# One transformer step: the turn into its second layer reordered, with the tile work shared out anew

### What does this kernel compute?

```
for l in range(2):
    sh, sc, gt = adaln(cond, w_ada[l], b_ada[l])   # one set for context, one for latent tokens
    h = y * (1.0 + sc) + sh
    o = even_mixer(h) if l == 0 else odd_mixer(h)
    y = layernorm(ALPHA * y + gt * o, ln_g[l], ln_b[l])

def odd_mixer(h, w_in, conv_w, conv_b, ln_g, ln_b, w_out):
    a, b, g = jnp.split(h @ w_in, 3, axis=-1)
    u = a * jax.nn.sigmoid(b)
    u = dwconv(u, conv_w) + conv_b
    u = jax.nn.silu(layernorm(u, ln_g, ln_b))
    return (u * jax.nn.silu(g)) @ w_out
```

### Which lines change?

Five edits, all but the last in the turn: ScalarE makes `w_hi` of slabs 2 and 3 ahead of the last square and the root; tile 0 is modulated into `full[0]` in SBUF in place of a PSUM bank; of tiles 3, 5, 7, 9, 11, 13 and 15 ScalarE makes the context part as well, and there, as on tile 0, it starts its latent part when the tile is scaled; VectorE's `w_lo` of slab 4 moves from tile 12 to tile 13; the two memsets of `up` move from in front of the moments to the third quarter of the output projection.

```diff
+CONTEXT_BY_ACT = (3, 5, 7, 9, 11, 13, 15)
+LOW_IN_RAMP = 13
...
+        def made_of(t):
+            return made[t % 3] if t else full[0][:]
+
+        def context_by_dve(t):
+            return t - sum(n < t for n in CONTEXT_BY_ACT)
...
                             if t == KD - 2:
                                 act.activation(rstd[:, T - 1:T], ones[:, 0:1], ACT.Sqrt)
+                                split_high(ODD, 0, 1)
...
             root(0, rstd_col, var_col)
-            split_high(ODD, 0, 1)
             for t in range(KD):
-                act.wait_ge(context_ready, t + 1)
-                act.activation(made[t % 3][:, TC:T], x[:, t, TC:T], ACT.Identity,
+                if t and t not in CONTEXT_BY_ACT:
+                    act.wait_ge(context_ready, context_by_dve(t) + 1)
+                else:
+                    act.wait_ge(scaled, t + 1)
+                if t >= 3:
+                    act.wait_ge(h_ready, KD + t - 2)
+                act.activation(made_of(t)[:, TC:T], x[:, t, TC:T], ACT.Identity,
                                bias=mod_next[:, 1, t, 1:2], scale=mod_next[:, 0, t, 1:2]).then_inc(full_ready, 1)
+                if t in CONTEXT_BY_ACT:
+                    act.activation(made_of(t)[:, 0:TC], x[:, t, 0:TC], ACT.Identity,
+                                   bias=mod_next[:, 1, t, 0:1], scale=mod_next[:, 0, t, 0:1]).then_inc(context_by_act, 1)
+                    act.wait_ge(context_by_act, CONTEXT_BY_ACT.index(t) + 1)
+                else:
+                    act.wait_ge(context_ready, context_by_dve(t) + 1)
                 act.wait_ge(full_ready, KD + t + 1)
-                act.activation(h_hi[:, t, :], made[t % 3], ACT.Copy).then_inc(top_ready, 1)
+                act.activation(h_hi[:, t, :], made_of(t), ACT.Copy).then_inc(top_ready, 1)
...
+                        if i == 2 and pair == 0:
+                            dve.wait_ge(kv_stored, 32 * HEADS)
+                            for e in range(2):
+                                step(dve.memset(up[e][:], 0.0))
...
-                    dve.tensor_scalar(made[t % 3][:, 0:TC], x[:, t, 0:TC], mod_next[:, 0, t, 0:1],
-                                      mod_next[:, 1, t, 0:1], ALU.mult, ALU.add).then_inc(context_ready, 1)
+                    if t not in CONTEXT_BY_ACT:
+                        if t >= 3:
+                            dve.wait_ge(h_ready, KD + t - 2)
+                        dve.tensor_scalar(made_of(t)[:, 0:TC], x[:, t, 0:TC], mod_next[:, 0, t, 0:1],
+                                          mod_next[:, 1, t, 0:1], ALU.mult, ALU.add).then_inc(context_ready, 1)
                     if t == 0:
                         center(1)
                     else:
                         input_low(1, t - 1)
-                    if t == 12:
+                    if t == LOW_IN_RAMP:
...
-            dve.wait_ge(kv_stored, 32 * HEADS)
-            for e in range(2):
-                step(dve.memset(up[e][:], 0.0))
             token_moments(0)
```

More of the change, by code:

```diff
@@ L428, in program @@
             sem(n) for n in ("u_ready", "pivot_ready", "pivot_applied", "energy_ready"))
-        mean_taken, mean_known, context_ready = sem("mean_taken"), sem("mean_known"), sem("context_ready")
+        mean_taken, mean_known = sem("mean_taken"), sem("mean_known")
+        context_ready, context_by_act = sem("context_ready"), sem("context_by_act")
         inv_var_ready, rstd_ready = sem("inv_var_ready"), sem("rstd_ready")
@@ L1109, in input_low @@
                 if layer:
-                    dve.wait_ge(context_ready, t + 1)
-                dve.tensor_tensor(h_lo[:, t, :], made[t % 3] if layer else full[t % 2][:], h_hi[:, t, :].bitcast(F32),
+                    dve.wait_ge(*((context_by_act, CONTEXT_BY_ACT.index(t) + 1) if t in CONTEXT_BY_ACT else
+                                  (context_ready, context_by_dve(t) + 1)))
+                dve.tensor_tensor(h_lo[:, t, :], made_of(t) if layer else full[t % 2][:], h_hi[:, t, :].bitcast(F32),
                                   ALU.subtract).then_inc(h_ready, 1)
@@ L1464, in normalise_input @@
                     dve.wait_ge(scaled, t + 1)
-                    if t >= 3:
-                        dve.wait_ge(h_ready, KD + t - 2)
-                    dve.tensor_scalar(made[t % 3][:, 0:TC], x[:, t, 0:TC], mod_next[:, 0, t, 0:1],
-                                      mod_next[:, 1, t, 0:1], ALU.mult, ALU.add).then_inc(context_ready, 1)
+                    if t not in CONTEXT_BY_ACT:
[3 more added lines that the diff above has]
+                                          mod_next[:, 1, t, 0:1], ALU.mult, ALU.add).then_inc(context_ready, 1)
                     if t == 0:
```

### What does the profiler show before the change?

The page is one execution under the profiler, slowest core; times in us unless marked ns, Lnnn a source line. Parts: engine busy times, 40 slices in busy tenths (PEclk is TensorE's granted clock), DMA queues, the critical chain, the costliest instruction groups (busy, mean ns, idle before and its releaser), DMA issues.

```text
span 2557.1 us, 39609 instructions
## 1 busy us (share of the span) xinstructions
PE 2509.1 (98%) x14119; PEld 2418.0 (95%) x14119; DVE 1962.3 (77%) x3390; ACT 930.6 (36%) x1227; POOL 899.7 (35%) x594
## 2 busy tenths in 40 slices
PE   6999999999999999999999999999999999999997
PEld 3699999999999999999999999999999999998886
DVE  3488898889888889889632389999999999574224
ACT  1233333333333333334322354433333333373222
POOL 0111111110011111111344566666666666572334
PEclk8999999999999999999999999999999999999999
DMA  9985665555565555564544434334434433464443
GB/s 389 346 226 180 200 200 197 183 194 196 193 208 196 187 191 194 195 201 154 164 140 136 140 111 133 122 129 137 135 129 132 135 130 131 163 218 159 141 162 103
DMA packets 134395, 446.17 MB, mean 174 GB/s; under 512 B 16832, under 2 KB 27360, under 8 KB 134160
## 3 DMA queue, kind: packets, MB, share of 16 engines
q1 hardware_dynamic: 115872, 409.23, 46.6%
q0 software_dynamic: 7328, 18.71, 3.7%
q10 hardware_dynamic: 11088, 16.80, 2.0%
HBM read 427.23 MB, written 15.19 MB: 173 GB/s over the span
## 4 chain that ended last, share of the span: by engine, by line
PE 92%; DVE 3%; DMA 3%; issue 1%; ACT 0%; SPq 0%; POOL 0%; DVEq 0%; ACTq 0%; POOLq 0%
PE bank L552 26%; PE bank L554 26%; PE bank L553 26%; PE bank L689 3%; PE bank L688 3%; PE bank L690 3%; DMA map<-in_w_ada_dram 3%; PE bank L651 1%; PE bank L568 1%; DVE w_lo L446 1%; DMA raw<-in_w_ada_dram 1%; DVE vk L1268 0%; DVE part L1173 0%; DVE probT L1290 0%; DVE o_lo L1317 0%
## 5 line engine op out<-in xcount | busy, mean ns | idle before, releaser
L552 PE MATMUL bank<-h_hi,w_hi 128*128 128x384 f32 x3543 | 1192.9, 337 | 4.0 <-DVE h_lo L1111 2.1
L554 PE MATMUL bank<-h_hi,w_lo 128*128 128x384 f32 x3543 | 1184.6, 334 | 0.0
L553 PE MATMUL bank<-h_lo,w_hi 128*128 128x384 f32 x3543 | 1184.2, 334 | 0.0
L825 ACT ACTIVATE w_hi<-raw 128x1024 fp32r<-128x1024 f32 x572 | 595.8, 1058 | 880.3 <-PE bank L554 436.8
L446 POOL TENSOR_TENSOR w_lo<-raw,w_hi 128x1024 fp32r<-128x1024 f32 x247 | 597.4, 2435 | 565.2 <-ACT w_hi L825 563.1
L552 PEld LDWEIGHTS bank<-h_hi,w_hi 128*128 128x128 f32 x3543 | 665.4, 188 | 21.6 <-issue 13.4
L553 PEld LDWEIGHTS bank<-h_lo,w_hi 128*128 128x128 f32 x3543 | 665.6, 188 | 0.6
L554 PEld LDWEIGHTS bank<-h_hi,w_lo 128*128 128x128 f32 x3543 | 665.3, 188 | 0.0
L446 DVE TENSOR_TENSOR w_lo<-raw,w_hi 128x1024 fp32r<-128x1024 f32 x325 | 396.8, 1237 | 299.6 <-ACT w_hi L825 287.6
L1584 DVE SCALAR_TENSOR_TENSOR bank<-up,cw,bank 128x399 f32<-128x399 f32 x896 | 487.0, 627 | 0.0
L1173 DVE SCALAR_TENSOR_TENSOR part<-raw,cond,part 128x512 f32<-128x512 f32 x450 | 308.4, 747 | 35.0 <-DMA raw<-in_w_ada_dram 35.0
(11 more groups left out here) (216 smaller groups left out, 1944.8 us busy)
## 6 DMA issues: line engine op xcount, KB each, us to landing
raw<-in_w_in_even_dram SPq DMA_DIRECT2D x256, 512.0 KB, 4.2
raw<-in_w_in_odd_dram SPq DMA_DIRECT2D x192, 512.0 KB, 3.3
raw<-in_w_ada_dram SPq DMA_DIRECT2D x120, 512.0 KB, 4.1
map<-in_w_ada_dram SPq DMA_DIRECT2D x64, 512.0 KB, 13.6
raw<-in_w_out_even_dram SPq DMA_DIRECT2D x64, 512.0 KB, 3.8
raw<-in_w_out_odd_dram SPq DMA_DIRECT2D x64, 512.0 KB, 3.3
gates<-sg ACTq DMA_DIRECT2D x32, 192.0 KB, 2.2
lg<-gates ACTq DMA_DIRECT2D x32, 192.0 KB, 3.7
```

What stands on the lines that cost most here:

```text
L552: pe.matmul(out, w_hi[slot][:, t, :], hi[:, kk, :], start=(kk == 0), stop=False)
L553: pe.matmul(out, w_hi[slot][:, t, :], lo[:, kk, :], start=False, stop=False)
L554: mm = pe.matmul(out, w_lo[slot][:, t, :], hi[:, kk, :], start=False, stop=last)
L825: act.activation(w_hi[mine][:], raw[slot][:], ACT.Copy).then_inc(hi_ready, 1)
```

### How fast was the old version?

| | |
|---|---|
| median of 3 runs | 2561.93 us (2561.92 to 2562.80) |
| profiled execution | 2558.66 us |
| its span in the trace | 2557.1 us |
| TensorE busy | 2509.1 us (98%) |
| VectorE, ScalarE, GpSimd busy | 77%, 36%, 35% |

### Faster or slower?

The edit hardly moved the run time (+0.15%).

| | before | changed |
|---|---|---|
| median of 22 runs each | 2558.91 us (2558.11 to 2562.80) | 2563.80 us (2560.17 to 2565.84) |
| profiled execution | 2558.66 us | 2560.17 us |

The ratio is 1.0015 (95% interval 1.0009 to 1.0020), which is +3.8 us (2.3 to 5.1): slower, by less than 0.2%; the two medians of the table lie 4.9 us apart. The profiled execution of the changed kernel was the shortest of its 22, a warning that its trace need not show all that the others pay.

The account below looks back on a forecast made before the run. TensorE's work plus its idling at head, turn and tail bounds the kernel. Terms +1.54, -0.35, -0.4 and +1.3 give +2.1 us on a base of 2561.93: 2564.0 us, range 2560.8 to 2566.5.

Parts of the forecast that it names:

- The mean's square held: At the moments, GpSimd's earlier low half of slab 2 blocks VectorE's square of the mean: +1.54 us on the root.
- Tile 0 in SBUF: At tile 0, context part and low half wait for GpSimd's centrings, but tile 2's wait goes: -0.35 us in sum.
- Seven context parts: From tile 2 to tile 12, a pair of tiles takes 2.64 us, not 2.74: about 0.4 us gained.
- Slab 4 behind tile 12, held by slab 5: At the turn's end, VectorE's low half waits for GpSimd's; TensorE starts slab 4 +2.05 us late, +1.3 without the hold.
- Memsets: Moved from a place where VectorE waits anyway to one with idleness right after: worth 0, costs 0.
- The clock's second fall: TensorE, idle about 4 of 5 us before slab 4, drops to half clock again: +5.5 us in all, 2567.4; 15 in 100.
- rival D: TensorE's clock falls to half again around slab 4's start: +5.5 us, 2567.4; 15 in 100.
- The signs named in advance: Trace marks in the turn: square 1.5 to 2 us, slab 4's low half about 1.9, clock 1.00 from 1473.

Follow-up runs that it names:

- experiment 2: Changed kernel, but the mean is also written to PSUM and its square takes one input from there: 2561.27 us, ratio 1.0008.
- Experiment 11: Changed kernel with tile 0 in a PSUM bank again, the rest of the change kept: 2561.80 us, ratio 1.0012.
- experiment 4: Kernel before with only the high halves of slabs 2 and 3 moved ahead of the last square: 2560.12 us, ratio 1.0004.
- experiment 7: Kernel before run again without an edit, for a second profile: 2559.50 us, ratio 1.0002.
- experiment 12: Kernel before with only the two memsets moved: 2559.14 us, ratio 1.0000.
- experiment 5: Changed kernel, but VectorE makes slab 4's low half at tile 12 again, ahead of that tile's low half: 2560.53 us, ratio 1.0008.
- experiment 9: Changed kernel with twelve spare TensorE products, six ahead of each wait for tile 12 and slab 4: 2561.40 us, ratio 1.0007.
- experiment 1: Changed kernel run again without an edit, for a second profile and its spread: 2563.46 us, ratio 1.0013.
- experiment 3: Changed kernel, but ScalarE makes the high halves of slabs 2 and 3 behind the root again: 2564.78 us, ratio 1.0017.
- experiment 8: Changed kernel with one square input and tile 0 in PSUM, and slab 4's low half at tile 12 again: 2559.66 us, ratio 0.9999.

### Why was the prediction right, and where it was not?

**The turn, step by step**, from VectorE's last read:

| point | before | changed | difference | forecast |
|---|---|---|---|---|
| variance (L1438, L1463) starts | 2.65 | 4.17 | +1.52 | +1.54 |
| tile 0 scaled | 3.89 | 5.77 | +1.88 | +1.54 |
| tile 2 scaled | 7.71 | 8.87 | +1.16 | +1.2 |
| tile 12 scaled | 21.39 | 22.60 | +1.21 | +0.8 |
| TensorE takes tile 12 | 25.86 | 27.03 | +1.17 | +0.8 |
| slab 4's first product | 26.50 | 28.87 | +2.37 | +2.05 |

- *The mean's square held*: right in mechanism and size; 2.04 us, and gone with the second SBUF input (experiment 2).
- *Tile 0 in SBUF*: right in sum, for partly other reasons. The root's spreading took 0.90 us in place of 0.54 (TensorE's first row above), since the clock was already at half (0.50 in 1464 and 1465); that I had not foreseen. The context part was not held: it began 0.16 us before the end of GpSimd's first centring and took 0.34, where I had 0.7. The low half was held 0.27. Experiment 11 prices the part at 0.3.
- *Seven context parts*: the step that failed. I had a pair of tiles at 2.64 us. It takes 2.74 (1471.59 to 1474.33), as long as before. Most of the missing 0.1 us is ScalarE's spacing from latent part to copy on the tiles whose context part VectorE makes: 0.66 us and not 0.59.

```profile
1472.62 0.57 ACT L1000 ACTIVATE bank<-x,mod_next 128x256 f32<-128x256 f32 x1 [0.23 <-DVE bank L1493]
1473.28 0.49 ACT L1009 ACTIVATE h_hi<-bank 128x384 fp32r<-128x384 f32 x1
```

  The change put a second semaphore wait between these two. Behind tile 0 the spacing is 0.65 to 0.66 in every profile with that code and 0.59 to 0.61 in the four of the kernel before, with or without a part of the change (before, experiments 4, 7 and 12). No experiment takes this wait away by itself.

  The 0.4 us that I booked as a gain is missing from the sum, and is nearly all of the difference between +2.05 and +2.37.
- *Slab 4 behind tile 12, held by slab 5*: right; 1.92 us, TensorE's new wait 1.05, and 1.0 us back when the order is undone (experiment 5).
- *Memsets*: 0, right (experiment 12).
- *The clock's second fall*: this was rival D, at 15 in 100. It should have had far more. It is in one of the changed kernel's two profiles and in five of its variants, and filling the waits gives 2.1 to 2.4 us back (experiment 9). D had named the idleness just ahead of slab 4 as a sum (about 4 us; it was 2.75 in the first profile and 3.73 in experiment 1), and I discounted it by a single wait, the one of 1.71 us that had not lowered the clock. It is the sum that goes with the fall.
- *The signs named in advance*: the square at 2.04 us, slab 4's low half at 1.92 and TensorE's two waits came as described. The pairs (2.74, for 2.6 to 2.7), tile 0's context part (0.34, for more than 0.41) and the clock (1.00 from 1474 and not 1473 on) did not. And the prediction was to be wrong if TensorE waited again after 1500: it does not in the first profile, but it waits 2.04 us at 2305 in experiment 1. That TensorE waits nowhere behind the turn was read from one profile of the kernel before, and holds for that profile.

The forecast was +2.1 us, and the measured change is +3.8 (2.3 to 5.1). The turn accounts for 2.4 of it. The rest, 1.4 us by the ratio and 2.5 by the medians, has the size of what a second half-clock stretch of 3.4 or 6.8 us loses (up to 1.7 or 3.4). That the predicted 2564.0 lies 0.2 us from the measured 2563.8 is luck in part: the three runs given for the kernel before had a median 3 us above that of 22 runs, and this made up for what the forecast lacked. The holds and their sizes are shown. How often the clock falls again in a timed run is not, and neither is the share of the wait at 2298 to 2305 us. That wait, 1 to 2 us long, is in the profiles of experiments 1, 3, 8 and 12 (in 12 0.98 us, on the kernel before but for the memsets); it too is a low half of VectorE's beside one of GpSimd's, and it comes and goes in both kernels.

### What carries over to other kernels?

Before work on GpSimd is made to start earlier, list what VectorE does in that span. In these traces the smallest instruction with two SBUF inputs, or from SBUF to SBUF with one, was held until GpSimd's instruction ended (1.9 and 1.6 us), and where it stands in the chain that everything waits for, the gain turns into a loss of that length. Putting one operand in PSUM avoided it; letting VectorE go first moved the hold to GpSimd, where it delayed nothing in these traces. Where TensorE waits several times in a row, add the waits: their sum, not the longest, went with the fall of the clock, which cost another 3.1 us in the profile of experiment 1. And take several profiles before a difference of a few microseconds is explained from one.

### What did the runs show of the hardware?

- A VectorE instruction of three columns (0.16 us) with two SBUF inputs was held 1.9 us, to the end of GpSimd's instruction (which ended 0.03 us before it). With one of its inputs in PSUM it took 0.16 us beside the same GpSimd instruction (experiment 2).
- A single-input VectorE instruction from SBUF to SBUF was held too: 1.94 for 0.34 us (experiment 3) and 0.65 for 0.34 (experiment 2). The same operation into PSUM took 0.41 to 0.42 us each of the 155 times in the turns of the fourteen profiles, whatever GpSimd did.
- Each of the two engines was held when it came second: VectorE's low half of slab 4 took 1.92 us behind GpSimd's of slab 5, and GpSimd's took 2.93 for 2.37 behind VectorE's (experiment 5).
- The clock's second stretch at half came in two lengths, 3.4 and 6.8 us. It came with no single wait at the end of the turn longer than 1.45 us, and in experiment 9 twelve products of 0.17 us that nobody reads went with its absence and made the timed kernel 2 us faster.
